# A hybrid decoder layer: columns by transposes and a strided sum, the gate of linear attention in three products, and moved loads

## The chip, the cores and the metric

The kernel runs on one core of a Trainium2 chip. The metric is the device time of one execution in microseconds (us). TensorE multiplies matrices, VectorE and ScalarE do elementwise work, GpSimd does a little elementwise work and issues transfers, and SyncE issues transfers only.

## The reference, cut to what matters

One decoder layer over 1024 tokens of width 1024, all in float32. A conditioning vector gives six rows of 1024 values (shift, scale and gate, twice). The part around the change is this:

```
ada = silu(c) @ w_ada + b_ada
shift1, scale1, gate1, shift2, scale2, gate2 = split(ada, 6)
h = rms_norm(x) * (1 + scale1) + shift1
q_a, k_a, v_a, q_g, k_g, v_g, g_out, z_lr = split(h @ w_in)
attn  = sliding_window_attention(q_a, k_a, v_a, sinks, rel_bias)     # window 128, 8 heads
log_a = log_sigmoid(z_lr @ w_gate_up + b_gate) / 16                  # rank 16 -> 256
o     = gla_chunked(q_g, k_g, v_g, log_a)                            # 4 heads, chunks of 64
gla   = rms_norm(o) * gla_norm_g * silu(g_out)
x = x + gate1 * (concat(attn, gla) @ w_out)
x = x + gate2 * (relu(h2 @ W1) ** 2 @ W2)                            # h2: second norm, scale and shift
out = rms_norm(x) * final_norm_g
```

## The kernel before, in words

Each engine has its own program, written out by hand, and the programs meet at semaphores. Most products are done as three fp32r products: an operand is split into a high part (a rounded copy by ScalarE) and a low part (the rest, a subtraction by VectorE), and high x high, high x low and low x high are added in PSUM. `PRODUCTS` names the three. A few small products are plain fp32.

*First stage.* x is normalised and turned in 128x128 blocks by TensorE (`turn_half`). Meanwhile the first two modulation rows, scale and shift, come in four chunks of 256 columns (`ada_first`, SyncE). For each chunk `chunk_sum` on TensorE leaves four partial rows in the partitions 0, 32, 64 and 96; ScalarE copies them to `chunk_rows`; `chunk_columns` on TensorE multiplies 128 columns at a time by a column of ones, which adds the partial rows and makes a column of them; VectorE adds the bias in `first_columns`. With a chunk's columns there, `norm_affine` (VectorE) and `norm_hi` (ScalarE) apply scale and shift to two of the eight blocks, `norm_lo` makes their low parts, and `first_slot` on TensorE multiplies them with the first weight slot. `z_sum` multiplies the 16 columns of z the same way, again with four partial sums in partitions 0, 32, 64 and 96.

*Projection.* Weight slots 1 to 4 follow (`stationary_weights`), each split by ScalarE (`split_hi`) and VectorE (`split_lo`); between them VectorE sums the other four modulation rows piece by piece (`ada_part`). Their weights are loaded by GpSimd into the ring `ada_w`, 32 pieces of 0.5 MB, each issued when the piece three or four before it has been used. TensorE adds each row over the partitions in `ada(part)`, and ScalarE copies it out (`row_copy`). The rows gate1 and gate2 are written to DRAM by SyncE and read back to all partitions (`gate_row_store`, `gate_load`). The attention bias is computed for 384 distances, written to DRAM, copied there 128 times (`bias_copies`), and read back with a falling offset into `bias`. `fill` loads weight slots and waits for the slot before the last to be split.

*Gate of linear attention.* z (`z_t`) times `w_gate`, in plain fp32, into four banks. VectorE and ScalarE make decays of it (`gates`) while TensorE runs the wide products of slots 5 and 6 (`wide_pass`).

*Attention blocks.* Eight blocks of 128 tokens. `front` makes the scores, `gla_scores` and `gla_keys` those of linear attention, `g_out` the output gate's projection (slots 7 and 8), `gla_out_of` the state and output products, `probs_turned` and `attend` the rest. VectorE's part is `scores`, `gla_mask`, `normalise`, `gla_state_b` and `gla_next_state`. The first block (n = 0) is written apart from the loop. Then follow the output projection and the two products of the feed-forward part, which make up most of the time.

## Time and profile before

| what | value |
|---|---|
| time of three runs | 1041.7, 1043.59, 1044.31 us (median 1043.59) |
| time of the profiled execution | 1042.2 us |
| its span | 1040.4 us |
| TensorE matmul busy | 1019.5 us (98%) |
| VectorE busy | 697.1 us (67%) |
| ScalarE busy | 473.4 us (45%) |
| GpSimd busy | 93.3 us (9%) |
| granted TensorE clock, mean | 0.998 of full |

A row of a timeline gives the start and the length in us, the engine, the line of the code, the operation, what it writes and reads, the shapes, and how many instructions the row stands for. A bracket holds the idle time of the engine just before and what ended it. In a list of waits a line gives who waited for whom, the total, the number of waits and the longest. Where one product is shown as two instructions (fp32), it is run in two passes.

### The profile page before, as it was taken

How to read it: one execution, taken by the hardware profiler on the slowest of the kernel's cores; microseconds unless marked ns; L12 is line 12 of the kernel's file. 1: busy time of each engine (PE TensorE's matmuls, PEld its weight loads, DVE VectorE, ACT ScalarE, POOL GpSimd, SP SyncE). 2: the span in 40 equal slices, each digit the busy share in tenths (PEclk: the TensorE clock that was granted, in tenths of full speed). 3: DMA queues.
4: the chain of work that ended last, by engine and by line, in shares of the span. 5: the costliest groups of instructions: out<-in, count | busy, mean ns of one | idle time of the engine just before them, and what ended most of it. 6: DMA issues, size and time to landing. Idle time of an engine off the chain costs nothing.

```text
span 1040.4 us, 12983 instructions
## 1 busy us (share of the span) xinstructions
PE 1019.5 (98%) x5023; PEld 818.1 (79%) x5023; DVE 697.1 (67%) x926; ACT 473.4 (45%) x786; POOL 93.3 (9%) x123
## 2 busy tenths in 40 slices
PE   5999999999999999999999999999999999999997
PEld 4677777877777888888888888888888888888885
DVE  4566768788885356997554564563659964478886
ACT  7320012377775104865455455456333334345343
POOL 0111210022322000000000000000331000101100
PEclk9999999999999999999999999999999999999999
DMA  9977841300002723137344444238997332555624
GB/s 333 310 219 255 278 155 41 102 1 2 1 1 82 202 81 139 64 110 268 133 161 158 154 161 146 105 122 288 353 379 251 103 101 81 200 184 169 212 104 162
DMA packets 94356, 165.81 MB, mean 159 GB/s; under 512 B 15547, under 2 KB 44636, under 8 KB 94172
## 3 DMA queue, kind: packets, MB, share of 16 engines
q1 hardware_dynamic: 82412, 122.48, 34.8%
q0 software_dynamic: 11888, 42.55, 11.5%
q8 instruction: 40, 0.66, 0.3%
q14 instruction: 16, 0.13, 0.0%
HBM read 127.23 MB, written 39.34 MB: 160 GB/s over the span
## 4 chain that ended last, share of the span: by engine, by line
PE 90%; DMA 4%; DVE 3%; ACT 1%; SPq 1%; issue 1%; DVEq 0%; ACTq 0%
PE bank L1234 28%; PE bank L1184 26%; PE bank L935 15%; PE bank L716 6%; PE bank L1195 3%; PE bank L840 2%; PE bank L966 2%; PE bank L977 1%; PE bank L999 1%; DMA ada_w<-in_w_ada 1%; DMA ada_chunk<-in_w_ada 1%; PE bank L1053 1%; DMA dn_t<-in_w_mlp_out 1%; PE bank L794 1%; PE bank L1064 1%; DMA raw<-in_w_out 1%
## 5 line engine op out<-in xcount | busy, mean ns | idle before, releaser
L1234 PE MATMUL bank<-dn_hi,hid_hi 128*128 128x512 f32 x448 | 174.3, 389 | 0.0
L1234 PE MATMUL bank<-dn_lo,hid_hi 128*128 128x512 f32 x448 | 174.3, 389 | 0.0
L1234 PE MATMUL bank<-dn_hi,hid_lo 128*128 128x512 f32 x448 | 174.3, 389 | 0.0
L2332 ACT ACTIVATE hid_hi<-hid_raw 128x1024 fp32r<-128x1024 f32 x56 | 58.9, 1052 | 153.1 <-PE bank L1234 153.1
L1813 DVE TENSOR_TENSOR hid_lo<-hid_raw,hid_hi 128x1024 fp32r<-128x1024 f32 x56 | 68.4, 1222 | 84.6 <-ACT hid_hi L2332 84.5
L935 PE MATMUL bank<-w_hi,act_hi 128*128 128x512 f32 x252 | 100.6, 399 | 0.4 <-DVE w_lo L1300 0.2
L935 PE MATMUL bank<-w_hi,act_lo 128*128 128x512 f32 x252 | 98.3, 390 | 0.0
L1680 DVE TENSOR_TENSOR up_lo<-up_raw,up_hi 128x1024 fp32r<-128x1024 f32 x48 | 58.7, 1224 | 58.9 <-ACT up_hi L2225 58.9
L935 PE MATMUL bank<-w_lo,act_hi 128*128 128x512 f32 x252 | 98.1, 389 | 0.0
L1234 PEld LDWEIGHTS bank<-dn_hi,hid_lo 128*128 128x128 f32 x448 | 84.1, 188 | 17.6
L1234 PEld LDWEIGHTS bank<-dn_lo,hid_hi 128*128 128x128 f32 x448 | 84.1, 188 | 17.4
L1234 PEld LDWEIGHTS bank<-dn_hi,hid_hi 128*128 128x128 f32 x448 | 84.1, 188 | 17.3
L1184 PE MATMUL bank<-h_hi_T,up_hi 128*128 128x512 f32 x224 | 87.2, 389 | 0.3 <-ACT hid L2295 0.3
L1184 PE MATMUL bank<-h_hi_T,up_lo 128*128 128x512 f32 x224 | 87.2, 389 | 0.0
L1184 PE MATMUL bank<-h_lo_T,up_hi 128*128 128x512 f32 x224 | 87.1, 389 | 0.0
L2225 ACT ACTIVATE up_hi<-up_raw 128x1024 fp32r<-128x1024 f32 x48 | 50.5, 1058 | 70.0 <-PE bank L1184 55.4
L2017 ACT ACTIVATE w_hi<-raw 128x2048 fp32r<-128x2048 f32 x11 | 21.0, 1913 | 123.5 <-PE bank L716 83.2
L1184 PE MATMUL bank<-h_hi,up_hi 128*128 128x512 f32 x184 | 71.9, 391 | 0.3 <-DVE h_lo L1720 0.3
L1184 PE MATMUL bank<-h_hi,up_lo 128*128 128x512 f32 x184 | 71.6, 389 | 0.0
L1184 PE MATMUL bank<-h_lo,up_hi 128*128 128x512 f32 x184 | 71.6, 389 | 0.0
L657 POOL DMA_DIRECT2D dn_ring<-in_w_mlp_out x24 | 17.4, 728 | 494.0 <-PE bank L1184 395.5
L935 PEld LDWEIGHTS bank<-w_hi,act_hi 128*128 128x128 f32 x252 | 47.3, 188 | 16.3 <-issue 5.9
(272 smaller groups left out, 1951.2 us busy)
## 6 DMA issues: line engine op xcount, KB each, us to landing
hidden_forms<-hid SPq DMA_DIRECT2D x56, 512.0 KB, 3.1
hid_raw<-hidden_forms SPq DMA_DIRECT2D x56, 512.0 KB, 4.0
ada_w<-in_w_ada POOLq DMA_DIRECT2D x32, 512.0 KB, 6.9
up_raw<-in_w_mlp_in SPq DMA_DIRECT2D x32, 512.0 KB, 5.4
dn_ring<-in_w_mlp_out POOLq DMA_DIRECT2D x24, 512.0 KB, 5.9
raw<-in_w_in SPq DMA_DIRECT2D x34, 256.0 KB, 4.7
ada_chunk<-in_w_ada SPq DMA_DIRECT2D x16, 512.0 KB, 8.6
dn_t<-in_w_mlp_out POOLq DMA_DIRECT2D x16, 512.0 KB, 8.3
```

The costliest lines, as they stand in the source:

```text
L716: mm = pe.matmul(bank[2 * half + m][:, :], w, act(b)[:, k, half * HALF:half * HALF + HALF], start=(n == 0), stop=(n == 3 * KT - 1))
L840: mm = pe.matmul(bank[2 * half + m][:, :], w, act(y)[:, k, half * HALF:half * HALF + HALF], start=(k == 0 and n == 0), stop=(k == KT - 1 a ...
L935: mm = pe.matmul(b, tok_act(i, 4 * part + k, t), wsl(j, s % 2)[:, k * HALF:(k + 1) * HALF], start=(part == 0 and n == 0), stop=(part == 1 ...
L966: mm = pe.transpose(bank[2 + kb][:, h * P:(h + 1) * P], prob[:, 4 * g + h, kb * P:(kb + 1) * P], ident[:, :])
L1184: mm = pe.matmul(b, (up_hi, up_lo)[x][f % 4][:, k, m * P:(m + 1) * P], (h_hi, h_lo)[y][name][:, k, :], start=(UP_STARTS[i] and n == 0), st ...
L1195: return pe.matmul(bank[UP_BANKS[i][m]][:, :], (up_hi, up_lo)[x][i % 4][:, k, m * P:(m + 1) * P], (h_hi, h_lo)[y][name][:, k, :], start=st ...
L1234: mm = pe.matmul(b, (hid_hi, hid_lo)[x][n % 2][:, k, t * P:(t + 1) * P], (dn_hi, dn_lo)[y][n % 2][:, k, :], start=(first and i == 0), stop ...
L1680: v.tensor_tensor(up_lo[f % 4][:, :, :], up_form(f), up_hi[f % 4][:, :, :], ALU.subtract).then_inc(s_wlo, 1)
L1813: v.tensor_tensor(hid_lo[n % 2][:, ks, :], hid_raw[n % 2][:, ks, :], hid_hi[n % 2][:, ks, :], ALU.subtract).then_inc(s_dlo, 1)
L2017: a.activation(w_hi[:, par, :], raw[:, par, :], ACT.Copy).then_inc(s_hi, 1)
L2225: a.activation(up_hi[f % 4][:, :, :], up_form(f), ACT.Copy).then_inc(s_whi, 1)
L2332: a.activation(hid_hi[n % 2][:, ks, :], hid_raw[n % 2][:, ks, :], ACT.Copy).then_inc(s_dhi, 1)
```

## The change

1. `chunk_columns` turns the four blocks of `chunk_rows` by 128x128 transposes; VectorE then adds the four columns 0, 32, 64 and 96 of each block in one strided reduction (`col_sum`) and adds the bias in two operations. A wait is added: a set starts when the columns of the set before are made.
2. On SyncE's queue the loads of z, of the one-hot table and of the relative bias move behind the third chunk and the second half of the first weight slot.
3. The copies of the attention bias and the load of gate1 move from behind slot 5 to behind slot 8 and the store of gate2's row; the load of gate2 follows them at once.
4. z and `w_gate` are split into high and low parts, and the gate is made of three fp32r products for each of the four banks. `w_gate` and the gain get a place of their own, and GpSimd loads them after the first of its four rows in place of after the last.
5. In the first attention block TensorE runs linear attention's scores and keys ahead of the first `g_out`, the second `g_out` part takes the high weights first (`high_first_pass`), and VectorE runs the second scores ahead of the mask and the first normalisation ahead of the state.

```diff
@@ -232,8 +232,9 @@
     g_copy = at(132, "g_copy", [GLA_HEADS * DV])
     g_low = at(142, "g_low", [GLA_HEADS * DV])
     prob = at(134, "prob", [HEADS, 2 * P])
-    z_t = at(113, "z_t", [T])
-    w_gate = at(134, "w_gate", [GLA_HEADS * DK])
+    z_hi, z_lo = at(113, "z_hi", [T], F32R), at(117, "z_lo", [T], F32R)
+    w_gate = at(125, "w_gate", [GLA_HEADS * DK])
+    w_gate_hi, w_gate_lo = at(126, "w_gate_hi", [GLA_HEADS * DK], F32R), at(127, "w_gate_lo", [GLA_HEADS * DK], F32R)
     ada_acc = at(146, "ada_acc", [2, D])
     cum = at(146, "cum", [2, T])
     bias = at(146, "bias", [HEADS, 2 * P])
@@ -441,15 +443,15 @@
             for k in range(KT // 2):
                 sp.dma_start(raw_k(0)[:, k, :], w_in_d[:, k, QG0:QG0 + 256]).then_inc(s_raw[0], 16)
             ada_first(1)
+            sp.wait_ge(s_nrm[0], 1)
+            ada_first(2)
+            for j in range(2, 4):
+                sp.dma_start(raw_k(0)[:, 2 * j:2 * j + 2, :], w_in_d[:, 2 * j:2 * j + 2, QG0:QG0 + 256]).then_inc(s_rest, 16)
             sp.wait_ge(s_set, 3)
             with nc.allow_non_contiguous_dma(reason="16 columns of each row"):
                 sp.dma_start(z_pad[:, :, 0:RANK], w_in_d[:, :, Z0:Z0 + RANK]).then_inc(s_small, 16)
             sp.dma_start(onehot_sb, bucket_onehot).then_inc(s_small, 16)
             sp.dma_start(rel_ext[0:BUCKETS, :], rel_bias).then_inc(s_small, 16)
-            sp.wait_ge(s_nrm[0], 1)
-            ada_first(2)
-            for j in range(2, 4):
-                sp.dma_start(raw_k(0)[:, 2 * j:2 * j + 2, :], w_in_d[:, 2 * j:2 * j + 2, QG0:QG0 + 256]).then_inc(s_rest, 16)
             sp.wait_ge(s_nrm[1], 2)
             ada_first(3)
             fill(1, 1, q_columns(0))
@@ -486,7 +488,7 @@
 
             def gate_load(i, gate):
 
-                sp.wait_ge(s_row_out, 16 * (i + 1))
+                sp.wait_ge(s_row_out, 32)
                 sp.dma_start(gate[:, :], bass.AP(tensor=gate_rows, offset=i * D, ap=[[0, P], [1, D]])).then_inc(s_gate_in, 16)
 
             sp.wait_ge(s_rows, 1)
@@ -495,11 +497,11 @@
             one_row = bass.AP(tensor=bias_rows, offset=0, ap=[[0, P], [1, HEADS * 384]])
             for s in range(4):
                 fill(SLOT_T + s, (SLOT_T + s) % 2, wide_rows((VG0, GO0)[s // 2], s % 2))
-                if s == 0:
-                    sp.wait_ge(s_rows_out, 16)
-                    sp.dma_start(bias_copies.ap(), one_row).then_inc(s_bias, 16)
-                    gate_load(0, gate1)
             gate_row_store(1, 5)
+            sp.wait_ge(s_rows_out, 16)
+            sp.dma_start(bias_copies.ap(), one_row).then_inc(s_bias, 16)
+            gate_load(0, gate1)
+            gate_load(1, gate2)
             sp.wait_ge(s_bias, 16)
             sp.wait_ge(s_gate_s, 8)
             sp.wait_ge(s_gate_v, 8)
@@ -507,7 +509,6 @@
                 falling = bass.AP(tensor=bias_copies, offset=2 * 384 * i + P - 1,
                                   ap=[[HEADS * 384 - 1, P], [384, 2], [1, 2 * P]])
                 sp.dma_start(bias[:, 2 * PAIR_OF[i]:2 * PAIR_OF[i] + 2, :], falling).then_inc(s_bias, 16)
-            gate_load(1, gate2)
             fill(SLOT_O, SLOT_O % 2, out_rows(0, 0))
 
             def residual(*tiles):
@@ -618,6 +619,14 @@
             pool.wait_ge(s_ada_first[2 * NCK - 1], 32)
             pool.wait_ge(s_ada_full, 2)
             for part in range(2, 6):
+                if part == 3:
+                    pool.wait_ge(s_z_full, 1)
+                    pool.memset(w_gate[:, :], 0.0).then_inc(s_set, 1)
+                    pool.wait_ge(s_set, 5)
+                    for r in range(COPIES):
+                        pool.dma_start(w_gate[r * COL:r * COL + RANK, :], w_gate_up[0]).then_inc(s_wg, 16)
+                    with nc.allow_non_contiguous_dma(reason="128 gains, one a partition"):
+                        pool.dma_start(gain_col, gla_norm_g[0].rearrange("(p a) -> p a", a=1)).then_inc(s_wg, 16)
                 if part in (2, 5):
                     if part == 5:
                         pool.wait_ge(s_ada_sum, 1)
@@ -628,14 +637,6 @@
                         pool.wait_ge(s_ada_used, j - 3)
                     pool.dma_start(ada_w[:, j % 4, :], w_ada_d[:, k, part * D:(part + 1) * D])\
                         .then_inc(s_ada_w[j % 4], 16)
-            pool.wait_ge(s_ada_used, 4 * KT)
-            pool.memset(w_gate[:, :], 0.0).then_inc(s_set, 1)
-            pool.wait_ge(s_set, 5)
-            for r in range(COPIES):
-                pool.dma_start(w_gate[r * COL:r * COL + RANK, :], w_gate_up[0]).then_inc(s_wg, 16)
-            with nc.allow_non_contiguous_dma(reason="128 gains, one a partition"):
-                pool.dma_start(gain_col, gla_norm_g[0].rearrange("(p a) -> p a", a=1)).then_inc(s_gn, 16)
-
             pool.wait_ge(s_gate_v, 10)
             pool.memset(a_mask[:, :, :], 0.0).then_inc(s_zeros, 1)
             pool.memset(state_a[:, :, :], 0.0).then_inc(s_zeros, 1)
@@ -755,6 +756,7 @@
                 if part == 2:
                     pe.wait_ge(s_b_col, 1)
                     pe.wait_ge(s_z_out, 2)
+                    pe.wait_ge(s_z_lo, 2)
                 else:
                     pe.wait_ge(s_row_copied, part - 2)
                 if part in (2, 5):
@@ -799,10 +801,10 @@
             def chunk_columns(c):
 
                 pe.wait_ge(s_sum_out, c + 1)
+                if c > 0:
+                    pe.wait_ge(s_ada_col, c)
                 for i in range(4):
-                    col = (1 - i // 2) * KT + 2 * c + i % 2
-                    mm = pe.matmul(bank[4][:, col:col + 1], chunk_rows[:, c, i * P:(i + 1) * P], ones[:, 0:1],
-                                   start=True, stop=True, skip_group_check=True)
+                    mm = pe.transpose(bank[4][:, i * P:(i + 1) * P], chunk_rows[:, c, i * P:(i + 1) * P], ident[:, :])
                 mm.then_inc(s_ada_full, 1)
 
             def z_sum(j):
@@ -906,26 +908,31 @@
                                       gks_t[:, 0, (4 * half + t) * P:(4 * half + t + 1) * P], ident[:, :])
                 mm.then_inc(s_full, 1)
 
-            pe.wait_ge(s_z_out, 2)
-            pe.wait_ge(s_wg, 16 * COPIES)
+            pe.wait_ge(s_z_out, 3)
+            pe.wait_ge(s_z_lo, 3)
             for tt in range(2):
                 for half in range(2):
                     i = 2 * tt + half
                     pe.wait_ge(s_free, G_G + i - 3)
-                    pe.matmul(bank[i][:, :], w_gate[:, tt * P:(tt + 1) * P],
-                              z_t[:, half * HALF:(half + 1) * HALF], start=True, stop=True).then_inc(s_full, 1)
-
-
-            def high_first_pass(s, t, b):
+                    for n, (w, z) in enumerate(((w_gate_hi, z_hi), (w_gate_hi, z_lo), (w_gate_lo, z_hi))):
+                        mm = pe.matmul(bank[i][:, :], w[:, tt * P:(tt + 1) * P], z[:, half * HALF:(half + 1) * HALF],
+                                       start=(n == 0), stop=(n == 2))
+                    mm.then_inc(s_full, 1)
+
+
+            def high_first_pass(s, t, b, part, last):
 
                 pe.wait_ge(s_hi, s + 1)
                 for k in range(4):
                     for i in range(2):
-                        pe.matmul(b, tok_act(i, k, t), wsl(0, s % 2)[:, k * HALF:(k + 1) * HALF],
-                                  start=(k == 0 and i == 0), stop=False)
+                        pe.matmul(b, tok_act(i, 4 * part + k, t), wsl(0, s % 2)[:, k * HALF:(k + 1) * HALF],
+                                  start=(part == 0 and k == 0 and i == 0), stop=False)
                 pe.wait_ge(s_lo, s + 1)
                 for k in range(4):
-                    pe.matmul(b, tok_act(0, k, t), wsl(1, s % 2)[:, k * HALF:(k + 1) * HALF], start=False, stop=False)
+                    mm = pe.matmul(b, tok_act(0, 4 * part + k, t), wsl(1, s % 2)[:, k * HALF:(k + 1) * HALF],
+                                   start=False, stop=(part == 1 and k == 3))
+                if last is not None:
+                    mm.then_inc(last, 1)
 
             def wide_pass(s, t, b, part, last, ks=range(4)):
 
@@ -1069,15 +1076,15 @@
             pe.wait_ge(s_free, G_T + 6)
             pe.wait_ge(s_gate_v, 10)
             front(0, 0, first=True)
-            pe.wait_ge(s_free, G_O)
-            g_out(0, 0)
-            front(0, 1, first=True)
             pe.wait_ge(s_row_copied, 4)
             pe.wait_ge(s_ada_col, NCK + 2)
             pe.wait_ge(s_rows, 1)
             gla_scores(0, first=True)
             gla_keys(0)
-            g_out(0, 1)
+            pe.wait_ge(s_free, G_O)
+            g_out(0, 0)
+            front(0, 1, first=True)
+            high_first_pass(SLOT_T + 3, 0, bank[3][:, :], 1, s_sg_full)
             gla_out_of(0)
 
             for n in range(1, NT):
@@ -1102,7 +1109,7 @@
                           s_full if part == 1 else (s_o_rows if t == NT - 1 else None))
 
             pe.wait_ge(s_sc_free, 4 * NT)
-            high_first_pass(SLOT_O, 0, bank[O_BANK[0]][:, :])
+            high_first_pass(SLOT_O, 0, bank[O_BANK[0]][:, :], 0, None)
             out_pass(0, 0, 1)
             probs_turned(NT - 1, 0)
             pe.wait_ge(s_st_b, NT)
@@ -1370,11 +1377,12 @@
             def first_columns(c):
 
                 v.wait_ge(s_ada_full, c + 1)
-
-                def pair(o):
-                    return o[:, 0:2 * KT].rearrange("p (a k) -> p a k", a=2)[:, :, 2 * c:2 * c + 2]
-
-                v.tensor_tensor(pair(ada_col), pair(bank[4]), pair(b_col), ALU.add).then_inc(s_ada_col, 1)
+                groups = bank[4][:, :].rearrange("p (b i r) -> p b i r", b=4, r=COL)
+                own.link(v.tensor_reduce(col_sum, groups[:, :, :, 0], AX.X, ALU.add))
+                for i, part in enumerate((1, 0)):
+                    cols = slice(part * KT + 2 * c, part * KT + 2 * c + 2)
+                    ins = v.tensor_tensor(ada_col[:, cols], col_sum[:, 2 * i:2 * i + 2], b_col[:, cols], ALU.add)
+                ins.then_inc(s_ada_col, 1)
 
             def first_half_lo():
                 v.wait_ge(s_act, 1)
@@ -1452,10 +1460,17 @@
             for half in range(2):
                 features(0, half, G_F + 2 * half)
             split_lo(2, 0)
+            for half in range(2):
+                cols = slice(half * HALF, (half + 1) * HALF)
+                v.wait_ge(s_z_out, half + 1)
+                v.tensor_tensor(z_lo[:, cols], bank[5 + half][:, :], z_hi[:, cols], ALU.subtract).then_inc(s_z_lo, 1)
 
             v.memset(v_tok[:, 0, :], 0.0)
             ada_part(2)
             for s in range(1, 5):
+                if s == 2:
+                    v.wait_ge(s_z_out, 3)
+                    v.tensor_tensor(w_gate_lo[:, :], w_gate[:, :], w_gate_hi[:, :], ALU.subtract).then_inc(s_z_lo, 1)
                 for half in range(2):
                     features(s, half, G_F + 4 * s + 2 * half)
                 if s < 4:
@@ -1621,11 +1636,11 @@
 
             scores(0, 0, first=True)
             split_lo(SLOT_T + 3, (SLOT_T + 1) % 2)
+            scores(0, 1, first=True)
             v.wait_ge(s_at_full, 1)
             gla_mask(0)
-            scores(0, 1, first=True)
+            normalise(0, 0)
             gla_state_b(0)
-            normalise(0, 0)
             normalise(0, 1)
             gla_next_state(0)
             LINKS = 12
@@ -2089,7 +2104,7 @@
             split_hi(1, 1, None)
             a.wait_ge(s_z_full, 1)
             for half in range(2):
-                a.activation(z_t[:, half * HALF:(half + 1) * HALF], bank[5 + half][:, :], ACT.Copy).then_inc(s_z_out, 1)
+                a.activation(z_hi[:, half * HALF:(half + 1) * HALF], bank[5 + half][:, :], ACT.Copy).then_inc(s_z_out, 1)
 
             def row_copy(part):
                 a.wait_ge(s_row_full, part - 1)
@@ -2099,6 +2114,9 @@
                 split_hi(s, s % 2, G_F + 4 * (s - 1))
                 if s > 2:
                     row_copy(s - 1)
+                if s == 3:
+                    a.wait_ge(s_wg, 16 * (COPIES + 1))
+                    a.activation(w_gate_hi[:, :], w_gate[:, :], ACT.Copy).then_inc(s_z_out, 1)
 
             for tt in range(2):
                 a.wait_ge(s_gate_v, 2 * tt + 1)
```

Left out are the vector `col_sum`, the renamed semaphores (`s_gn` is gone, its loads count on `s_wg`; `s_z_lo` is new) and the waits on them in the output projection.

## Rows read from the trace of the kernel before

**Rows 1.** The page: busy time, share of the span, instructions.

```profile
PE 1019.5 (98%) x5023; PEld 818.1 (79%) x5023; DVE 697.1 (67%) x926; ACT 473.4 (45%) x786; POOL 93.3 (9%) x123
```

**Rows 2.** Waits of TensorE in the whole span: total, times, longest.

```profile
PE bank L765 <- DVE ada_acc L1328: 1.5, 1, 1.5
...
PE bank L966 <- DVE prob L1567: 0.5, 1, 0.5
...
PE bank L935 <- DVE w_lo L1300: 0.2, 1, 0.2
```

**Rows 3.** Timeline of TensorE, first 62 us: start, us, instructions, idle before.

```profile
22.70 0.95 PE L804 MATMUL bank<-ones,chunk_rows 128*128 128x1 f32 x8
23.51 2.70 PE L786 MATMUL bank<-ident,x_nrm 128*128 128x128 f32 x20
...
56.34 0.50 PE L840 MATMUL bank<-act_lo,w_hi 128*128 128x512 f32 x1
```

**Rows 4.** Timeline of VectorE, columns of scale and shift, and two like operations.

```profile
23.76 0.16 DVE L1377 TENSOR_TENSOR small<-bank,small 128x4 f32<-128x4 f32 x1
23.96 0.81 DVE L1394 TENSOR_SCALAR act_affine<-act_full,small 128x1024 f32<-128x1024 f32 x1
24.80 1.89 DVE L1367 COPY act_full<-bank 128x512 f32<-128x512 f32 x3
...
55.06 1.22 DVE L1400 TENSOR_TENSOR act_lo<-act_affine,act_hi 128x1024 fp32r<-128x1024 f32 x1
...
155.26 0.23 DVE L1342 SCALAR_TENSOR_TENSOR small<-bank,small 128x8 f32<-128x8 f32 x2
...
204.75 1.22 DVE L1556 TENSOR_REDUCE small<-prob 128x4 f32<-128x1024 f32 x1
```

**Rows 5.** Timeline of VectorE, around z, the row sums, and a like subtraction.

```profile
81.73 1.87 DVE L1449 COPY q_t<-bank 128x512 f32<-128x512 f32 x3
...
107.51 1.28 DVE L1328 SCALAR_TENSOR_TENSOR ada_acc<-ada_w,small,ada_acc 128x1024 f32<-128x1024 f32 x1 [1.66 <-DMA ada_w<-in_w_ada]
...
224.47 0.68 DVE L1573 TENSOR_TENSOR act_lo<-bank,act_hi 128x512 f32 x1
```

**Rows 6.** Timeline of TensorE, the first row sum.

```profile
84.75 0.64 PE L765 MATMUL bank<-ada_acc,ones 128*32 128x256 f32 x8
```

**Rows 7.** Timeline of GpSimd, transfers of ada_w and w_gate.

```profile
76.06 0.53 POOL L629 DMA_DIRECT2D ada_w<-in_w_ada  x1 [3.42 <-DVE ada_acc L1328]
...
150.28 1.94 POOL L635 DMA_DIRECT2D w_gate<-in_w_gate_up  x4 [0.29 <-POOL w_gate L632]
```

**Rows 8.** Timeline of SyncE's queue, bias copies and bias loads.

```profile
91.80 0.57 SPq L500 DMA_DIRECT2D bias_copies<-bias_rows  x1
...
113.41 53.14 SPq L415 DMA_DIRECT2D raw<-in_w_in  x12
...
195.67 1.91 SPq L509 DMA_DIRECT2D bias<-bias_copies  x4
```

**Rows 9.** The chain that ended last, gate product and what follows.

```profile
156.21 3.44 PE bank L915 x8
159.65 43.56 PE bank L935 x192
```

**Rows 10.** Timeline of VectorE, first attention block.

```profile
208.49 0.77 DVE L1578 COPY_PREDICATED a_mask<-tri,bank 128x256 f32<-128x256 int32 x2
...
211.39 0.17 DVE L1558 TENSOR_TENSOR small<-small 128x4 f32<-128x4 f32 x1
212.36 0.61 DVE L1586 SCALAR_TENSOR_TENSOR state_b<-state_a,small,bank 128x128 f32<-128x128 f32 x2 [0.81 <-PE bank L1044]
...
213.29 1.15 DVE L1567 TENSOR_SCALAR prob<-prob,small 128x256 f32<-128x256 f32 x4
```

**Rows 11.** Timeline of TensorE, first attention block.

```profile
211.59 0.68 PE L1044 MATMUL bank<-gv_tok,gks_tok 64*64 64x128 f32 x16
...
214.49 1.10 PE L966 MATMUL bank<-ident,prob 128*128 128x128 f32 x8 [0.52 <-DVE prob L1567]
```

More of the change, by code:

```diff
@@ L276, in build @@
     ssq_first = vec(NT)
+    col_sum = vec(4)
     mx, nm, sd, es, rs, den = (vec(HEADS) for _ in range(6))
@@ L361, in build @@
     AB_FIRST = 16 * 4 * KT // 4
-    BACK_FIRST = (32, 16 * COPIES)
+    BACK_FIRST = (32, 16 * (COPIES + 1))
     SQ_FIRST = ROOT_FIRST = RMS_FIRST = 4
@@ L1673, in _ @@
             scaled_lo(SLOT_O + 1)
-            v.wait_ge(s_gn, 16)
+            v.wait_ge(s_wg, 16 * (COPIES + 1))
             v.wait_ge(s_gate_in, 16)
```

4 lines of the change are left out of this document (2 added, 2 removed).

## The prediction

> **What bounds the kernel now.** The page comes first. TensorE is busy for 1019.5 of the 1040.4 us span, and no other engine comes near that [rows 1]. So an edit is worth what it takes off TensorE's own work or off its waits, and work moved between the other engines is worth nothing until it makes TensorE wait. The second view is therefore TensorE's list of waits. Beyond the start-up it holds little: 1.5 us for a row sum of the modulation (`ada(3)`), 0.5 us at the first turn of probabilities, 0.2 us for one low weight part [rows 2]. The third view, TensorE's timeline of the first 62 us, shows matmuls set end to end. Its end is tied to VectorE, though: the last products start at 56.34 [rows 3], 0.06 us after `norm_lo(7)` ends at 55.06 + 1.22 = 56.28 [rows 4]. The other timelines then say for each moved step what stands beside it. This kernel's measurement can tell about 0.3%, 3.1 us, from no change.
>
> The sum is made against the profiled execution: span 1040.4 us, time 1042.2 us, so 1.8 us lie around the span. The three timed runs are 1041.7 to 1044.31 with median 1043.59, which is 1.4 us above the profiled one.
>
> **1. Columns of scale and shift.** Removed are four times four fp32 products with a one-column moving operand. The first set starts at 22.70 and the next work at 23.51, so a set holds TensorE for 0.81 us [rows 3]. In its place come four 128x128 transposes. The twenty beside it take (26.21 - 23.51)/20 = 0.135 us each [rows 3], so a set costs 0.54 us and gives back 0.27 us. Each set also waits until the previous columns are added, which happened long before.
>
> VectorE pays for it. One addition becomes a strided sum of 16 elements, a wait for itself, and two additions. The nearest rows for the short sum are the reads of turned columns from PSUM with the same stride, two in 0.23 us, and the addition itself, 0.16 us [rows 4]. The long reduction over 1024 elements took 1.22 us [rows 4]. Sixteen elements stand near the first, so I take 0.16 us. From one linked short operation to its successor is 23.96 - 23.76 = 0.20 us, and a second unlinked one adds 0.23 - 0.16 = 0.07 us [rows 4]. So VectorE reaches `norm_affine` E = 0.27 us later.
>
> Does that reach TensorE? At the first chunk it does: VectorE goes on to three copies from 24.80 [rows 4], and the last transposes of the second half wait for the first of them. That is +0.27, and TensorE's own saving there turns into waiting. At the second and the fourth chunk TensorE takes up the products that wait for the new columns at once, as at 56.34, so each costs +0.27 - 0.27 = 0. The third chunk has other products to run in between, so it gives -0.27. Sum: 0.0 us. Bounds: E at 0.16 (no more than one short operation) gives 3 x 0.16 - 3 x 0.27 = -0.3 us; E at 1.22 + 0.07 = 1.29 gives 3 x 1.29 - 3 x 0.27 = +3.1 us, and up to +0.9 more when the third chunk's slack is used up as well.
>
> **2. z's load.** z, the one-hot table and the relative bias move behind the third chunk's loads and half of the first weight slot on SyncE's queue. These land earlier and z later. No wait of TensorE for any of them is in the list [rows 2], so 0, below and above. z is first multiplied late in the stage, so only a landing later than that would cost.
>
> **3. Bias copies, gate rows and the row sum.** The bias copies, 128 x 3072 floats or 1.5 MB, were issued at 91.80 [rows 8], and the 0.5 MB load of `gate1` right behind. In that stretch VectorE waits for `ada_w`; the last piece is taken up at 107.51 after 1.66 us of waiting [rows 5], and TensorE stands for 1.5 us [rows 2]. From 91.80 to 107.51 the four last pieces of this part (2 MB), a weight slot (1 MB) and these 2 MB pass: 5 MB in some 16 us. With 2 MB gone, an estimate from those rows is 2/5 x 16 = 6 us earlier, four times what is needed. So the wait goes: -1.5 us; bounds 0 and -1.5. What is late next in that stage is TensorE itself.
>
> In their new place the copies go out behind the last wide weight slot and must have landed when the bias is read back at 195.67 [rows 8], which waits for the gates. TensorE's wide products from 159.65 to 203.21 [rows 9] are the cover. SyncE has issued the weight slots ahead of them at 113.41 + 53.14 = 166.6 [rows 8], so about 28 us are left for what is under 16 us of traffic even at the rate above. `gate2`'s load moves ahead with it and is needed later still. Cost 0; without the cover the first scores would wait by whatever is left of the landing.
>
> **4. The gate in fp32r.** Four fp32 products of 512 columns take 3.44 us [rows 9]. Twelve fp32r products of the kind that follows, 43.56/192 = 0.227 us each, take 2.72 us [rows 9]: -0.72 us. VectorE's additions behind them are no faster; their next consumer is a product a stage on. If TensorE had to wait for these additions 0 would be left.
>
> The new splits: z's low part is two subtractions from PSUM at 0.68 us [rows 5], 1.36 us in front of the first row sum. VectorE finishes that sum just after 81.73 and TensorE comes for it at 84.75 [rows 5, 6]. The same shift applies to the copies that free the banks, the first 0.6 us after the sum. So 84.75 - 81.79 - 1.36 leaves 1.6 us of slack: 0. If the cover were gone it is 1.36 us. The parts of `w_gate`, half as wide, I put at 0.4 us each on VectorE and ScalarE, after the sum of a row that TensorE then still has slack for. GpSimd issues `w_gate` and the gain, a memset and five transfers, between two `ada_w` loads. Ahead of the load at 76.06 it waited 3.42 us [rows 7]. The four copies take 1.94 us, a fifth transfer another 0.49; the wait behind the memset is 0.29 us and the memset I put at as much [rows 7]: 3.0 us, just inside. What queues behind on GpSimd is `ada_w` for the next row, which VectorE takes up only in the next slot. Cost 0; bound +1.5 if it brought the stall of part 3 back.
>
> **5. First attention block.** TensorE now runs linear attention's scores and keys before the first gate product, and VectorE takes the second scores ahead of the mask. Before, the mask starts at 208.49 and the last short operation of the second scores at 211.39 [rows 10]. Exchanged, the mask ends where the pair ended, about 211.6. The state products start at 211.59 [rows 11] and now need the mask at that moment, so the 0.2 us saved ahead of them is waited away. Behind them normalising comes before the state. VectorE starts it at 211.6; two short operations and four scalings end near 213.2, so the probabilities are there 1.2 us before 214.49, where TensorE stood 0.5 us for them [rows 2, 10, 11]. The state follows, 0.6 us [rows 10], to 213.7, and the products that read it last 0.4 us, my estimate from the gap. TensorE goes on near 214.2 in place of 214.49: -0.3 us; bounds -0.5 (the whole wait) and +0.3, should the state be the later one.
>
> **Sum.** 0.0 + 0 - 1.5 - 0.72 - 0.3 = -2.5 us. Span 1037.9, profiled time 1039.7, and on the median 1041.1 us, a ratio of 0.9976. All stages behind are tied to TensorE's progress, so the shift stays to the end.
>
> **The rivals.**
> - *The strided sum is dear* (the other side). If it costs as the reduction of 1.22 us does [rows 4], part 1 comes to +3.1 to +4.0 and the total to +0.6 to +1.5 us: 1044.2 to 1045.1. It decides above E = 1.1 us. For it: the only reduction in the trace is that long. Against it: that one reads 64 times as much. The Trainium skill, VectorE: DVE Perf Modes, section Rules for kernel authors, speaks against the change here: it calls `tensor_reduce` the slowest operation of this engine and advises restructuring. By that rule this rival's time is what one gets. Chance 0.06.
> - *The row sum stays late.* `ada_w` comes over GpSimd's queue one piece at a time, and its pace may hang on sharing with SyncE's queue at all, not on how much stands there. Then the weight slot alone keeps part 3 late, the 1.5 us stay, and the total is -1.0 us: 1042.6. The Trainium skill, DMA: Bandwidth & Descriptors, section Queues, rings and completion order, says that a transfer engine takes turns between the queues with work, a packet at a time, which would make that so while the slot lasts. Against it: 6 us are given back, 1.5 are needed. Chance 0.12.
> - *More than forecast.* If the first stage were paced by TensorE alone, the four sets would give 4 x 0.27 = 1.1 us, the block 0.7 us with both waits, and the total is -4.0 us: 1039.6. Against it: the 0.06 us at 56.34. Chance 0.16.
> - *The change doesn't do what it says:* the copies are waited for in their new place and eat the gain: 1043.6. Chance 0.04.
>
> **How the numbers follow.** My case has 0.62, its own range 1040.3 to 1042.3. With the median's scatter of about 1 us it falls mostly within 3.1 us; a tail of 0.11 lies beyond. Faster by over 0.3% is that tail and most of the third rival, 0.25; slower by over 0.3% needs the first rival at its worst or an unseen wait, 0.06; the rest, 0.69, is within. The range 1039.0 to 1044.2 takes in the second and third rivals and the lower end of the first.
>
> **What would show it.** Right: no wait of TensorE at the row sum; the gate products near 2.7 us; transposes near 0.5 us a set and products waiting for `norm_lo` about as before; bias loads still released by ScalarE's gates; the first turn of probabilities without a wait but the state products starting with the mask's end. Wrong: TensorE waiting for the strided sum by more than 0.5 us, for z, for the second row sum, or VectorE's first scores waiting for the bias.

## The result and the profile after

The changed kernel takes 1038.37 us (median of five runs: 1038.28, 1038.29, 1038.37, 1038.57, and one of 1465.69, at a mean granted clock of 0.656, that stands apart from all others and is left out of the ratio). The kernel before took 1042.31 us in the same session (1041.63 to 1044.31). The ratio is 0.9958, 95% interval 0.9946 to 0.9970, so about 4 us are gone. The forecast was 1041.1 with a range from 1039.0: the kernel is faster than the range allowed, by 0.6 us. The profiled execution has a span of 1036.5 us, against 1040.4.

The page after, its line of busy times [rows 1]:

```profile
PE 1017.6 (98%) x5011; PEld 817.7 (79%) x5011; DVE 699.0 (67%) x937; ACT 473.7 (46%) x787; POOL 93.2 (9%) x123
```

TensorE has 1.9 us less work, VectorE 1.9 us more. The rest of the 3.9 us must be waits, those of the start-up among them. The list of TensorE's waits after, which answers to [rows 2]:

```profile
PE bank L842 <- DVE act_lo L1408: 0.7, 2, 0.4
PE bank L788 <- DVE act_full L1374: 0.7, 1, 0.7
PE bank L1051 <- DVE a_mask L1593: 0.6, 1, 0.6
```

The row sum (1.5 us), the turn of probabilities and the low weight part have left the list. Three kinds of waits for VectorE have come in: two in the first stage, behind the strided sums, and the one for the mask. TensorE's timeline of the first stage after, for [rows 3]:

```profile
22.51 0.60 PE L807 MATMUL bank<-ident,chunk_rows 128*128 128x128 f32 x4
22.95 1.91 PE L788 MATMUL bank<-ident,x_nrm 128*128 128x128 f32 x16
25.54 0.66 PE L788 MATMUL bank<-ident,x_nrm 128*128 128x128 f32 x4 [0.68 <-DVE act_full L1374]
...
55.86 0.50 PE L842 MATMUL bank<-act_lo,w_hi 128*128 128x512 f32 x1 [0.33 <-DVE act_lo L1408]
```

The first set of transposes holds TensorE for 22.95 - 22.51 = 0.44 us; the three others for 0.36 to 0.41. VectorE's timeline at the second set after, for [rows 4], and then z's low part and the row sums, for [rows 5]:

```profile
32.33 0.17 DVE L1381 TENSOR_REDUCE small<-bank 128x4 f32<-128x16 f32 x1 [1.40 <-PE bank L807]
32.54 0.23 DVE L1384 TENSOR_TENSOR small<-small 128x2 f32<-128x2 f32 x2
32.80 0.81 DVE L1402 TENSOR_SCALAR act_affine<-act_full,small 128x1024 f32<-128x1024 f32 x1
...
66.41 1.28 DVE L1466 TENSOR_TENSOR z_lo<-bank,z_hi 128x512 fp32r<-128x512 f32 x2
...
79.70 1.22 DVE L1340 TENSOR_TENSOR ada_acc<-ada_acc,ada_b 1x1024 f32<-1x1024 f32 x1
...
94.59 1.29 DVE L1335 SCALAR_TENSOR_TENSOR ada_acc<-ada_w,small,ada_acc 128x1024 f32<-128x1024 f32 x1 [1.36 <-DMA ada_w<-in_w_ada]
97.37 2.67 DVE L1335 SCALAR_TENSOR_TENSOR ada_acc<-ada_w,small,ada_acc 128x1024 f32<-128x1024 f32 x2 [1.50 <-DMA ada_w<-in_w_ada]
101.51 1.29 DVE L1335 SCALAR_TENSOR_TENSOR ada_acc<-ada_w,small,ada_acc 128x1024 f32<-128x1024 f32 x1 [1.46 <-DMA ada_w<-in_w_ada]
102.71 0.42 DVE L1473 TENSOR_TENSOR w_gate_lo<-w_gate,w_gate_hi 128x256 fp32r<-128x256 f32 x1
```

The short sum takes 0.17 us, and the scaling starts 0.47 us after the sum's start; before it started 0.20 us after the addition's [rows 4]. So VectorE pays 0.27 us a set. The last piece of `ada(3)` is done at 102.8 and TensorE comes for it at 106.88, 4 us later. Before, the same piece was taken up at 107.51 [rows 5]. TensorE's timeline at the second row sum after:

```profile
106.56 0.39 PE L717 MATMUL bank<-act_hi,w_lo 128*128 128x512 f32 x1
106.88 0.64 PE L767 MATMUL bank<-ada_acc,ones 128*32 128x256 f32 x8
```

GpSimd's timeline after and then SyncE's queue, for [rows 7, 8]:

```profile
73.37 0.33 POOL L624 MEMSET w_gate<- 128x256 f32 x1
73.99 1.94 POOL L627 DMA_DIRECT2D w_gate<-in_w_gate_up  x4 [0.29 <-POOL w_gate L624]
75.92 0.56 POOL L629 DMA_DIRECT2D small<-in_gla_norm_g  x1
76.47 1.20 POOL L638 DMA_DIRECT2D ada_w<-in_w_ada  x2
```

```profile
164.44 0.55 SPq L502 DMA_DIRECT2D bias_copies<-bias_rows  x1
167.44 0.90 SPq L492 DMA_DIRECT2D gate<-gate_rows  x2
192.54 1.91 SPq L511 DMA_DIRECT2D bias<-bias_copies  x4
```

The chain that ended last, for [rows 9]: the gate products fall from 3.44 to 2.75 us.

```profile
154.16 2.75 PE bank L918 x12
156.92 43.53 PE bank L942 x192
```

The first attention block after, VectorE's timeline and then TensorE's, for [rows 10, 11]:

```profile
208.05 0.76 DVE L1593 COPY_PREDICATED a_mask<-tri,bank 128x256 f32<-128x256 int32 x2
...
209.12 1.14 DVE L1582 TENSOR_SCALAR prob<-prob,small 128x256 f32<-128x256 f32 x4
210.18 0.60 DVE L1601 SCALAR_TENSOR_TENSOR state_b<-state_a,small,bank 128x128 f32<-128x128 f32 x2
```

```profile
208.87 0.69 PE L1051 MATMUL bank<-gv_tok,gks_tok 64*64 64x128 f32 x16 [0.62 <-DVE a_mask L1593]
...
211.41 1.09 PE L973 MATMUL bank<-ident,prob 128*128 128x128 f32 x8
```

The state products start when the mask ends (208.05 + 0.76 = 208.81), and the turn of probabilities waits for nothing.

### The profile page after: what moved, and what is told of

Read it like the earlier page. It is cut to its first block, busy times and chain, and to the rows that moved or that the text cites. A ratio compares the mean times of both kernels' runs of the same rounds, so it can differ in the third digit from the quotient of the medians.

```text
span 1036.5 us, 12975 instructions
## 1 busy us (share of the span) xinstructions
PE 1017.6 (98%) x5011; PEld 817.7 (79%) x5011; DVE 699.0 (67%) x937; ACT 473.7 (46%) x787; POOL 93.2 (9%) x123
## 3 DMA queue, kind: packets, MB, share of 16 engines
q0 software_dynamic: 11888, 42.55, 11.4%
## 4 chain that ended last, share of the span: by engine, by line
PE 94%; DVE 2%; DMA 1%; ACT 1%; SPq 1%; issue 0%; DVEq 0%
PE bank L1241 29%; PE bank L1191 27%; PE bank L942 16%; PE bank L717 8%; PE bank L1202 3%; PE bank L842 2%; PE bank L973 2%; PE bank L984 1%; PE bank L1006 1%; DMA ada_chunk<-in_w_ada 1%; PE bank L1060 1%; PE bank L1071 1%; PE bank L796 1%; PE bank L1137 1%; PE bank L1051 0%; PE bank L1018 0%
## 5 line engine op out<-in xcount | busy, mean ns | idle before, releaser
L942 PE MATMUL bank<-w_hi,act_hi 128*128 128x512 f32 x248 | 98.4, 397 | 0.0
```

The source lines that it names most:

```text
L942: mm = pe.matmul(b, tok_act(i, 4 * part + k, t), wsl(j, s % 2)[:, k * HALF:(k + 1) * HALF], start=(part == 0 and n == 0), stop=(part == 1 ...
```

## The experiments

The table compares profiles: when TensorE starts a given instruction, less the time in the profile of the kernel before (first column). A part's worth is the difference between two rows of a column, so the start-up drops out of it.

| TensorE starts | before | changed | bias alone | columns alone | block alone | without gate | before again |
|---|---|---|---|---|---|---|---|
| second sum of the first chunk | 20.77 | -0.18 | -0.19 | -0.39 | -0.18 | -0.32 | -0.20 |
| second sum for z | 57.46 | -0.48 | -0.25 | -0.69 | -0.02 | -0.62 | -0.03 |
| row sum `ada(2)` | 84.75 | -0.47 | -0.25 | -0.68 | 0.00 | -0.59 | 0.00 |
| row sum `ada(3)` | 108.94 | -2.06 | -1.84 | -0.55 | +0.12 | -2.19 | +0.63 |
| row sum `ada(4)` | 131.73 | -2.04 | -1.80 | -0.51 | +0.14 | -2.17 | +2.28 |
| first scores | 203.12 | -2.75 | -1.79 | -0.52 | +0.14 | -2.17 | +2.27 |
| state products, second block | 227.49 | -3.13 | -1.78 | -0.49 | -0.25 | -2.55 | +2.27 |

In the changed kernel that makes: start-up -0.18, columns -0.30, row sum -1.59, gate -0.71, first block -0.38, and -0.77 behind the last row, down to the span's -3.9. The start-up is not the change's, as the kernel before again has -0.20 there.

**Part 3 alone.** The kernel before with the bias copies and both gate loads behind the last weight slot:

```
+            gate_row_store(1, 5)
+            sp.wait_ge(s_rows_out, 16)
+            sp.dma_start(bias_copies.ap(), one_row).then_inc(s_bias, 16)
+            gate_load(0, gate1)
+            gate_load(1, gate2)
```

> The kernel before with the bias copies and both gate loads moved, nothing else. Theory A (the wait of TensorE at the second row sum goes, nothing else happens): 1.5 to 1.6 us off the profiled span, to 1038.8, no wait at the row sum, and the two late waits of 0.3 us each (first and second weight transfer of the later stages) come and go as in any execution. Theory B (moving gate2's load also frees those two late transfers): 2.1 to 2.3 us off, both late waits gone. Theory C (the row sum stays late because its loads only ever get their share of the transfer engines): 0. If the scatter of the kernel before, 1041.6 to 1044.3, comes from this wait, the runs here lie within 0.5 us of one another.

Measured: 1040.18 us against 1041.83, ratio 0.9982 (0.9973 to 0.9991), eleven runs from 1039.84 to 1041.1. The wait at the row sum is gone, and the table has -1.59 between `ada(2)` and `ada(3)`. The row sum's gain is the bias move's alone, and it stays to the second block. The runs lie 1.26 us apart, not within 0.5 as the expectation said: the wait is not the whole of the scatter.

**Part 1 alone.** The kernel before with the four one-column products replaced by transposes and the strided sum:

```
-                    mm = pe.matmul(bank[4][:, col:col + 1], chunk_rows[...], ones[:, 0:1], ...)
+                    mm = pe.transpose(bank[4][:, i * P:(i + 1) * P], chunk_rows[...], ident[:, :])
...
-                v.tensor_tensor(pair(ada_col), pair(bank[4]), pair(b_col), ALU.add)
+                own.link(v.tensor_reduce(col_sum, groups[:, :, :, 0], AX.X, ALU.add))
```

> The kernel before with the columns by transposes and the strided sum, nothing else. By the prediction's step 0.0 us (sets of 0.54 us, VectorE 0.27 us later). By the trace after the change (sets of 0.36 to 0.44 us in place of 0.81 to 0.91, VectorE 0.27 us later) 0.3 us off at the start of slot 1. If the strided sum were dear, 3 us more. The wait at the second row sum stays and shifts with it.

Measured: 1041.17 us, ratio 0.9990 (0.9981 to 0.9999). In the table -0.30 between the first two rows. The seven profiles of kernels with the new columns have -0.24 to -0.31 there, those of kernels with the old ones -0.06 to +0.17. The time fell by more, 0.66 us; in the profile the rest lies in the start-up and behind the last row, and nothing ties it to the columns.

**Part 5 alone.** The kernel before with the new order in the first block, on TensorE and VectorE:

```
+            scores(0, 1, first=True)
             v.wait_ge(s_at_full, 1)
             gla_mask(0)
-            scores(0, 1, first=True)
+            normalise(0, 0)
             gla_state_b(0)
-            normalise(0, 0)
```

> The kernel before with the first attention block reordered on TensorE and VectorE, nothing else. By the prediction's step 0.3 us off, the state products still starting when the mask ends; by the trace after the change 0.4 us off at the second block. The rival, both waits gone, 0.7 us off. Other waits as before.

Measured: 1041.69 us, ratio 0.9997 (0.9988 to 1.0006). In the table -0.39 between the last two rows; the wait for probabilities is replaced by one of 0.6 us for the mask. The clock time can't tell 0.4 us from nothing, the marks can.

**All but part 4.** The changed kernel with the gate as four fp32 products:

```
-                    for n, (w, z) in enumerate(((w_gate_hi, z_hi), (w_gate_hi, z_lo), (w_gate_lo, z_hi))):
+                    pe.matmul(bank[i][:, :], w_gate[:, tt * P:(tt + 1) * P], z_t[...], start=True, stop=True)
```

> The changed kernel with the gate again in four fp32 products (w_gate stays in its new place and early load). By the prediction's step and the trace 0.7 us more than the changed kernel, 1039.1: gate products 3.4 us in place of 2.75. If the low parts of z ahead of the first row sum cost TensorE anything, less than 0.7 us more.

Measured: 1039.32 us, ratio 0.9973 (0.9963 to 0.9984). Between `ada(4)` and the first scores it gains 0.00 where the changed kernel gains 0.71.

**The two kernels again, unchanged.** Both were run once more as they are, the kernel before under a second name.

> The kernel before once more, unchanged. Theory A (the 0.2 to 0.3 us at the start, the late waits of 0.3 us near 350 and of 0.3 us near 717 belong to the moment and not to the change): the profile differs from the first one by some tenths in these three places alone, and its wait at the second row sum, 1.5 to 1.7 us, stands. Theory B (they belong to the kernel before): start and late waits as in the first profile, within 0.1 us.

> The changed kernel once more, unchanged. Theory A: marks up to 320 us as in its first profile within 0.2 us, and late waits of up to 0.6 us near 350 or 714 may appear, with the time then up to 1039.0. Theory B (the change frees these late transfers): no late wait, 1038.3 to 1038.6 again.

Measured: the changed kernel took 1038.40 us (1038.31 to 1039.15), and its profile has a late gap of 0.50 us at 713.6, as its theory A allowed. The kernel before took 1043.91 us under its second name, six of ten runs between 1043.82 and 1045.05 and four between 1041.55 and 1042.06; under its own name, on the same chip, 1041.80, with one of 19 runs above 1043. The profile of the kernel before, of an execution of 1044.37 us, shows what makes a long one long. Theory A was right that the start and the late waits move, but it let the row sum's wait stand at 1.5 to 1.7 us, and there it missed. First TensorE's wait, then TensorE's timeline behind it, then stretches of the span (columns: length, busy us of PE, PEld, DVE, ACT, POOL with instructions, granted clock, DMA share, GB/s):

```profile
PE bank L765 <- DVE ada_acc L1328: 2.2, 1, 2.2
```

```profile
109.57 0.64 PE L765 MATMUL bank<-ada_acc,ones 128*32 128x256 f32 x8 [2.16 <-DVE ada_acc L1328]
...
110.71 0.39 PE L716 MATMUL bank<-act_hi,w_lo 128*128 128x512 f32 x1
110.94 0.57 PE L716 MATMUL bank<-act_hi,w_hi 128*128 128x512 f32 x1
111.31 0.63 PE L716 MATMUL bank<-act_lo,w_hi 128*128 128x512 f32 x1
111.73 0.63 PE L716 MATMUL bank<-act_hi,w_lo 128*128 128x512 f32 x1
```

```profile
109.60:111.00 1.40, 1.40 (x12) 0.85 (x13) 1.40 (x3) 0.38 (x1) 0.53 (x1) 1.00 0.84 296
111.00:114.40 3.40, 3.40 (x10) 2.66 (x9) 3.40 (x4) 0.00 (x0) 0.00 (x0) 0.50 0.48 159
114.40:118.00 3.60, 3.60 (x17) 2.96 (x16) 3.29 (x4) 0.00 (x0) 1.30 (x3) 1.00 0.76 250
```

The row sum comes 0.63 us later than in the first profile, and then a second loss follows: from 111.0 to 114.4 the granted clock is 0.50, 1.2 in place of 2.4 GHz, and the products start 0.42 us apart in place of 0.23. In the table, `ada(4)` is 2.28 late, 1.65 more than `ada(3)`. From there to the second block nothing moves by more than 0.01 us. The mean granted clock that each run shows fits: 0.996 or 0.997 in the six runs above 1043, 0.998 or 0.999 in the four others. The same stretch in the first profile of the kernel before, where TensorE had stood 1.5 us:

```profile
111.00:114.40 3.40, 3.40 (x17) 2.81 (x16) 3.30 (x4) 0.00 (x0) 0.06 (x1) 1.00 0.30 117
```

**All but part 1.** The changed kernel with the one-column products back (the edit of part 1 reversed).

> The changed kernel with the columns again by products with a column of ones and one addition. By the marks up to slot 1, 0.3 us more than the changed kernel: 1038.7. By the times of the part alone (0.66 us off) 1039.0. By the prediction's step no difference.

Measured: 1038.70 us against 1038.40 of the changed kernel beside it, ratio to before 0.9967 (0.9955 to 0.9979). So 0.3 us again, from the other side.

**The mask first.** The changed kernel with the mask ahead of the second scores on VectorE, as before:

```
-            scores(0, 1, first=True)
             v.wait_ge(s_at_full, 1)
             gla_mask(0)
+            scores(0, 1, first=True)
```

> The changed kernel with the mask ahead of the second scores on VectorE, all else as changed. Theory A (in this block VectorE's and ScalarE's own chain decides): the wait of 0.6 us for the mask goes, but the second scores, their exponentials and with them ScalarE's copy of the output gate come 0.66 us later, so the turn of the probabilities' second half waits, and the block ends 0 to 0.3 us later. Theory B (the mask's wait is lost time): 0.5 to 0.6 us less, 1037.8.

Measured: 1038.95 us, ratio 0.9970 (0.9959 to 0.9981). The state products start at once, but the line that comes into the list of waits is

```profile
PE bank L1071 <- DVE state_b L1601: 0.3, 1, 0.3
```

and from the first scores to the second block's state products pass 224.56 - 200.17 = 24.39 us, against 224.36 - 200.37 = 23.99 in the changed kernel. That is 0.40 us more, all that part 5 gains: in the kernel before it takes 24.37. The wait for the mask is the cheaper of the two.

**Only `gate1`'s load moved.** The kernel before with the bias copies where they were and 0.5 MB less ahead of the row sum:

```
                     sp.dma_start(bias_copies.ap(), one_row).then_inc(s_bias, 16)
-                    gate_load(0, gate1)
             gate_row_store(1, 5)
+            gate_load(0, gate1)
```

> The kernel before with one thing moved: gate1's row is loaded (0.5 MB) behind the four wide weight slots; the bias copies (1.5 MB) stay where they were. Theory A (the row sum is late by the bytes that pass ahead of its last ada_w pieces, and the slower group of this kernel's times is a longer row-sum wait with half clock behind it): 0.5 MB at the 5 MB per 16 us of the profile is 1.6 us earlier, so TensorE's wait there is 0 to 0.5 us in place of 1.5 to 2.2, the clock stays whole, every time lies in 1039.8 to 1041, median 1040.4, about as with the whole part alone (1040.2). Rival B (only the bias copies count, as a transfer that reads and writes DRAM; the 0.5 MB load is free): the wait stays 1.5 us or more and the median is that of before, 1041.8, with both groups of times.

Measured: 1040.68 us against 1042.58, ratio 0.9984 (0.9975 to 0.9993). No wait at the row sum is left, and VectorE takes up the last two pieces together:

```profile
104.35 2.67 DVE L1328 SCALAR_TENSOR_TENSOR ada_acc<-ada_w,small,ada_acc 128x1024 f32<-128x1024 f32 x2 [2.25 <-DMA ada_w<-in_w_ada]
```

The load counts too, and not the copies alone, as theory A had it; whether by its bytes or by the number of its pieces isn't told apart. The scatter is not as narrow as it said: three of eleven runs lie above 1041, at 1041.59, 1041.75 and 1042.79, all three at a mean granted clock of 0.998. What makes these longer stays open.

**More traffic.** The kernel before with 0.39 MB more, 32 further copies of the bias row into a DRAM tensor that nothing reads:

```
+                    sp.dma_start(bias_more.ap(), more_row).then_inc(s_rows_out, 16)
                     sp.dma_start(bias_copies.ap(), one_row).then_inc(s_bias, 16)
```

> The kernel before with 0.39 MB more: 32 more copies of the bias row are written into a second DRAM tensor that nothing reads, right ahead of the bias copies. Theory A: the last ada_w pieces land 1.2 us later, TensorE's wait at the row sum goes from 1.5 to 2.2 us to about 2.7 to 3.4, the granted clock falls to half behind it in nearly every execution as it did behind 2.2 us, 1.2 + 1.65 us: median 1044.5 to 1045, hardly a time below 1043.5. Rival B (the clock's fall in the earlier run was chance and does not hang on the wait): +1.2 us and two groups of times as before, median about 1043.

Measured: 1045.28 us, eleven runs from 1044.7 to 1046.37, ratio 1.0024 (1.0015 to 1.0033). Its list of waits and its timeline, the row sum and what follows, and two stretches:

```profile
PE bank L768 <- DVE ada_acc L1331: 3.0, 1, 3.0
```

```profile
110.25 1.08 PE L768 MATMUL bank<-ada_acc,ones 128*32 128x256 f32 x8 [2.96 <-DVE ada_acc L1331]
111.26 0.80 PE L719 MATMUL bank<-act_hi,w_hi 128*128 128x512 f32 x1
111.86 0.63 PE L719 MATMUL bank<-act_lo,w_hi 128*128 128x512 f32 x1
...
113.56 0.39 PE L719 MATMUL bank<-act_hi,w_lo 128*128 128x512 f32 x1
```

```profile
109.60:111.00 1.40, 0.75 (x8) 0.23 (x8) 1.40 (x3) 0.00 (x0) 0.53 (x1) 0.69 1.04 389
111.00:114.40 3.40, 3.40 (x13) 2.53 (x10) 3.40 (x4) 0.39 (x1) 0.00 (x0) 0.62 0.65 216
```

The wait grows by 1.4 us, and the half clock, which now begins with the row sum itself, costs 1.5 us more: from `ada(3)` at 110.25 to `ada(4)` at 134.57 are 24.3 us, against 22.8 in the first profile of the kernel before. All eleven runs lie where only one of the 21 runs of the kernel before beside them does, or above, and all have a mean granted clock of 0.995 to 0.997. Theory A's sizes hold, its median was 0.3 us low.

**z's load early.** The changed kernel with z, the one-hot table and the relative bias back ahead of the third chunk's loads on SyncE's queue.

> The changed kernel with z's load, the one-hot table and the relative bias back ahead of the third chunk's loads on SyncE's queue. Theory A (the move of z's load is hidden on either side): as the changed kernel, 1038.4, ratio 0.9967. Rival B (it paid, through earlier chunk loads): the first stage's products start 0.1 to 0.3 us later, 1038.6.

Measured: 1038.77 us (1038.5 to 1039.26, four runs), ratio 0.9959 (0.9944 to 0.9974). Two runs are at 1038.5 and two above 1039; the profiled one of 1039.03 starts its first product 0.6 us later than the changed kernel's, at 9.85, and reaches the second sum for z 0.51 us later. All of that is start-up: from the second sum of the first chunk to the second sum for z pass 57.49 - 21.11 = 36.38 us, against 56.98 - 20.59 = 36.39 in the changed kernel. The move neither costs nor pays there.

**Scores drawn forward.** The changed kernel with the first softmax scores on TensorE ahead of the last wide products, and VectorE's share of them ahead of its last `gv_tok` copy and of `split_lo(8)`:

```
+            if t == NT - 1:
+                ...
+                scores(0, 0, first=True)
             full(G_T + t)
             v.tensor_copy(gv_tok[:, t, :], bank[t % 4][:, :]).then_inc(s_free, 1)
...
+            scores(0, 1, first=True)
             split_lo(SLOT_T + 3, (SLOT_T + 1) % 2)
             v.wait_ge(s_at_full, 1)
             gla_mask(0)
```

> The changed kernel with the first block's softmax scores drawn forward: TensorE runs both of their sets ahead of or between the last wide products, VectorE takes the first scores ahead of its last gv_tok copy and the second ahead of split_lo(8), so that the mask need not queue behind them. Theory A (the 0.62 us that TensorE stands for the mask are what is left to win there): the wait goes and the median is 0.6 to 0.7 us lower, 1037.7. Rival B (VectorE is full around 204 to 212, and what is drawn forward makes the last gv_tok copy or the low weight part late by as much): a new wait of 0.5 us or more on TensorE, 1038.4 or above.

Measured: 1038.50 us (1038.19 to 1038.79), ratio 0.9956 (0.9942 to 0.9970): not faster than the changed kernel. The wait for the mask is gone, yet the state products start at 208.83, where they started at 208.87. VectorE's timeline:

```profile
205.37 2.28 DVE L1313 TENSOR_TENSOR w_lo<-raw,w_hi 128x2048 fp32r<-128x2048 f32 x1
207.57 0.77 DVE L1602 COPY_PREDICATED a_mask<-tri,bank 128x256 f32<-128x256 int32 x2
```

The low weight part starts 1.84 us later than in the changed kernel (205.37 against 203.53) and takes as long, and TensorE's products that need it start at 207.71, 0.2 us after their turn. The other 0.4 us went into the small products, which stand in another order: scores, keys and transposes hold TensorE for 0.65 + 1.66 = 2.31 us (197.59 to 198.24 and 201.19 to 202.85) in place of 1.28 + 0.65 = 1.93 (200.37 to 201.65 and 204.58 to 205.23). The turn of probabilities and the second block's state products start 0.27 us earlier than in the changed kernel, and the end does not show it. So VectorE's work, as rival B had it, and the new order on TensorE together take the wait's place; the wait of 0.5 us that rival B named did not come.

## Why the prediction missed

**Where it failed: the base.** The sum was -2.5 us; the profiles have -3.9 for the whole and -3.0 for the parts that the sum names. The larger error is that it was "made on the median": 1043.59, the middle of 1041.7, 1043.59 and 1044.31. The text called the spread "the median's scatter of about 1 us" and carried it over to the changed kernel. But much of it belongs to what the change removes. Part 3 took "-1.5 us; bounds 0 and -1.5" from the one wait that one profile showed. An execution with the longer wait loses that and the half clock behind it, 0.63 + 1.65 = 2.3 us more, so the bound should have reached -3.8. The wait lengthened by hand brought all runs to 1044.7 or above; the wait removed by 0.5 MB less took the median to 1040.68; with the whole part moved, all eleven lie below 1041.2. That the two runs above 1043 under the base were of this kind is inferred: neither their profile nor their clock is known, and in the last session the kernel before shows runs of up to 1044.85 us at a mean clock of 0.998. The base is worth 1043.59 - 1042.31 = 1.3 us of the 2.7 that were missing; the same sum made on 1042.31 gives 1039.8, and on the 1041.8 of two later sessions (the third has 1042.58) 1039.3, both inside the range. The other 1.4 us are the columns (0.30), the start-up (0.18), what no part holds (0.77), and what parts 3 and 5 gave beyond their terms (0.17).

**1. Columns: a term mis-sized.** "A set costs 0.54 us" came from a row of twenty transposes [rows 3], over 2.70 us; that row holds a wait for VectorE that the view doesn't separate: in it the transposes start 0.11 us apart, and one gap of 0.37 us stands ahead of the seventeenth. The set holds TensorE for 0.36 to 0.44 us, so it gives back 0.37 to 0.50 instead of 0.27. E was exact at 0.27 us. On the chunks that wait for VectorE the gain outweighs E: at the last one the columns' operation starts 50.77 - 50.08 = 0.69 us after the set's start in place of 1.09, and -0.40 + 0.27 = -0.13 is what the marks show there. The total is -0.30 instead of 0.0, within the text's bounds, shown twice (alone, and taken out).

**2. z's load, right** as far as the runs can tell: 0.

**3. The row sum, right as to its mechanism**: -1.59 for -1.5. The waiting of VectorE for `ada_w` in this part fell from 9.9 to 4.3 us (1.36 + 1.50 + 1.46), 5.6 for the estimated 6. It is 8.4 us with 0.5 MB less ahead and 11.4 with 0.39 MB more. The copies in their new place, issued at 164.44, are waited for by nobody.

**4. The gate, right**: 3.44 to 2.75 us, -0.69 for -0.72. The covers held: z's low part takes 1.28 us (1.36), the first row sum is still ready at 80.92, 3.4 us ahead of TensorE, more than the 1.6 reckoned, as VectorE's waits for `ada_w` in that row shrank from 3.39 to 1.62 us; the loads of `w_gate` take GpSimd from 73.37 to 76.47, 3.1 us (3.0).

**5. The first block, nearly right**: -0.38 for -0.3, the state products start with the mask's end, and the state's products wait no longer than reckoned.

**What no part holds.** The last 0.77 us lie late in the span. In the profile of before TensorE's products stand 0.52 and 0.70 us apart at 350 and 717 us, in place of 0.23, behind a low weight part and behind a copy of ScalarE's into `hid`. The first shows in one other profile; the second in 12 of 14 profiles of all kernels, 0.45 to 0.88 us, and not in the changed kernel's first; its repeat has it. From the table's last row to the end of the span the fourteen profiles take 812.1 to 812.9 us: the first profile of the kernel before is the longest, the changed kernel's the shortest, and the others of both kinds mix in between. So most of this part differs between executions, and that it fell to the change here was luck. A few tenths may still be the change's; that stays open.

**The rivals.** The dear strided sum is out: 0.17 us where it needed 1.1. The Trainium skill, VectorE: DVE Perf Modes, section Rules for kernel authors, advises against `tensor_reduce` on a hot path as the engine's slowest operation; for 16 elements a partition the trace doesn't bear that out, with 0.17 us against 0.16 for the addition before it [rows 4]. The late row sum is out too. The Trainium skill, DMA: Bandwidth & Descriptors, section Queues, rings and completion order, has the transfer engines take turns between queues, which was read as keeping the pieces late while the weight slot lasts; the measured waits, 9.9 to 4.3 us, show that how much stands in the other queue decided, and whether the engines take turns no run here shows. "More than forecast" had the nearest time, 1039.6, but not the mechanism: the first stage still waits for VectorE (0.33 us at 55.86) and the block still waits for the mask.

## What to carry to other kernels

A kernel whose runs scatter by 3 us has something in it that varies: look for a wait that depends on transfers before taking the scatter as noise, since a change that removes the wait removes its share of the scatter as well (here eleven runs of part 3 alone spread over 1.3 us, thirty of the kernel before over 4.0). A wait of TensorE can cost more than its own length, because of the clock behind it, so price it with and without that. Take the duration of a short instruction from a row of few that stands between two others, not from a long run that may hide a wait.

## What the runs showed of the hardware

The clock: behind a wait of 2.2 us TensorE worked 1.4 us at full clock, then the granted clock was 0.50 (1.2 GHz) for 3.4 us while it was busy throughout, and 1.00 again after that; the cost was 1.65 us. Behind 3.0 us the row sum of eight small products already took 1.08 us in place of 0.64, and the cost was 1.5 us. Behind 1.5 to 1.7 us, in three profiles, the clock stayed at 1.00. That the same kernel fell there in six of ten runs under one name and in one of 19 under another, on one chip in one session, stays open: the transfers ahead of the row sum differ between the two profiles (the piece before the last two was taken up at 101.38 and 99.41), but part 5 alone took it up at 101.33 and waited 1.6 us with the clock at 1.00. What makes them differ was not tried.

A set of four fp32 transposes of 128x128 took 0.36 to 0.44 us where four fp32 products with a single moving column took 0.81 to 0.91.
